# The first weight unit loaded and split in two parts, fewer filler products, and the first column sum one unit later

**Profile.** The page is one execution under the profiler, slowest core; times in us unless marked ns, Lnnn a source line. Parts: engine busy times, 40 slices in busy tenths (PEclk is TensorE's granted clock), DMA queues, the critical chain, the costliest instruction groups (busy, mean ns, idle before and its releaser), DMA issues.

```text
span 2368.9 us, 31351 instructions
## 1 busy us (share of the span) xinstructions
PE 2345.1 (99%) x11094; PEld 1909.5 (81%) x11094; DVE 1312.3 (55%) x1870; ACT 1013.2 (43%) x1514; POOL 156.8 (7%) x137
## 2 busy tenths in 40 slices
PE   9999999999999999999999999999999999999998
PEld 8888888788888788888877778888877768888887
DVE  5444346677666743443364575554258997555424
ACT  4222225777777522232244444333234454433322
POOL 0000002434434000000000000000000000000000
PEclk9999999999999999999999999999999999999999
DMA  4222322222222233332221222333213222333321
GB/s 167 98 97 95 116 87 96 88 95 90 85 91 84 89 98 97 97 103 96 96 99 62 89 89 90 96 97 115 98 36 108 72 72 72 98 98 97 112 98 48
DMA packets 62185, 219.94 MB, mean 93 GB/s; under 512 B 7664, under 2 KB 12272, under 8 KB 62112
## 3 DMA queue, kind: packets, MB, share of 16 engines
q1 hardware_dynamic: 60944, 216.86, 28.0%
q10 hardware_dynamic: 1168, 2.12, 0.3%
HBM read 216.83 MB, written 2.12 MB: 92 GB/s over the span
## 4 chain that ended last, share of the span: by engine, by line
PE 91%; DVE 5%; ACT 2%; issue 2%; DMA 0%; SPq 0%; DVEq 0%; ACTq 0%
PE bank L2020 28%; PE bank L2022 27%; PE bank L2021 27%; DVE wL L2013 1%; PE bank L650 1%; PE bank L622 1%; PE bank L636 0%; PE bank L1109 0%; PE bank L1137 0%; PE bank L2416 0%; PE bank L2415 0%; PE bank L2414 0%; PE bank L1119 0%; DVE L L2112 0%; PE bank L1744 0%
## 5 line engine op out<-in xcount | busy, mean ns | idle before, releaser
L2020 PE MATMUL bank<-H,wH 128*128 128x512 f32 x2996 | 1179.3, 394 | 7.4 <-DVE L L2112 3.6
L2022 PE MATMUL bank<-H,wL 128*128 128x512 f32 x2996 | 1166.6, 389 | 0.0
L2021 PE MATMUL bank<-L,wH 128*128 128x512 f32 x2996 | 1166.4, 389 | 0.0
L2013 DVE TENSOR_TENSOR wL<-raw,wH 128x1024 fp32r<-128x1024 f32 (+1 forms) x359 | 467.2, 1308 | 602.1 <-ACT wH L2008 602.0
L2020 PEld LDWEIGHTS bank<-H,wH 128*128 128x128 f32 x2996 | 562.7, 188 | 133.7 <-issue 10.1
L2022 PEld LDWEIGHTS bank<-H,wL 128*128 128x128 f32 x2996 | 562.4, 188 | 118.7
L2021 PEld LDWEIGHTS bank<-L,wH 128*128 128x128 f32 x2996 | 562.7, 188 | 115.2 <-issue 1.9
L2008 ACT ACTIVATE wH<-raw 128x1024 fp32r<-128x1024 f32 (+1 forms) x359 | 394.4, 1107 | 211.6 <-PE bank L2022 202.5
L2230 ACT ACTIVATE H<-prod 128x512 f32 (+1 forms) x88 | 55.7, 632 | 243.8 <-DVE prod L2295 243.8
L2275 DVE TENSOR_TENSOR gate_s<-bank,rstd 128x512 f32<-128x512 f32 x88 | 60.8, 691 | 107.5 <-PE bank L2022 107.3
L2295 DVE TENSOR_TENSOR prod<-silu_g,bank 128x512 f32<-128x512 f32 x88 | 60.3, 685 | 80.1 <-PE bank L2022 74.0
(11 more groups left out here) (292 smaller groups left out, 1781.3 us busy)
## 6 DMA issues: line engine op xcount, KB each, us to landing
raw<-in_w_ffn_gu SPq DMA_DIRECT2D x88, 512.0 KB, 3.4
raw<-in_w_in SPq DMA_DIRECT2D x56, 512.0 KB, 3.6
raw<-in_w_ffn_down SPq DMA_DIRECT2D x32, 704.0 KB, 4.1
raw<-in_w_up_2a SPq DMA_DIRECT2D x44, 512.0 KB, 3.4
raw<-in_w_up_2b SPq DMA_DIRECT2D x44, 512.0 KB, 3.4
raw<-in_w_in_even SPq DMA_DIRECT2D x24, 512.0 KB, 4.2
raw<-in_w_in_odd SPq DMA_DIRECT2D x24, 512.0 KB, 3.5
raw<-in_w_down_2a SPq DMA_DIRECT2D x16, 704.0 KB, 4.6
```

What stands on the lines that cost most here:

```text
L2013: dve.tensor_tensor(w_l, raw_at(st, j), w_h.bitcast(F32), ALU.subtract).then_inc(S.lo_done, 1)
L2020: pe.matmul(out, w_h, xh[:, k0 + k], start=start and k == ks[0], stop=False)
L2021: pe.matmul(out, w_h, xl[:, k0 + k], start=False, stop=False)
L2022: last = pe.matmul(out, w_l, xh[:, k0 + k], start=False, stop=stop and k == ks[-1])
```

**Starting point.**

| | before |
|---|---|
| median of the timed runs | 2371.12 us |
| profiled execution, whole | 2370.75 us |
| its span in the profile | 2368.9 us |
| matmuls | 11094 |
| TensorE busy | 2345.1 us (99%) |
| VectorE busy | 1312.3 us (55%) |
| ScalarE busy | 1013.2 us (43%) |
| mean DMA rate | 93 GB/s |

**Task.**

```python
def _rmsnorm(x, g):
    y = xf * lax.rsqrt(jnp.mean(xf * xf, axis=-1, keepdims=True) + EPS)
    return (y * g).astype(x.dtype)

def _swiglu(h, w_gu, w_down):
    g, u = jnp.split(h @ w_gu, 2, axis=-1)
    return (jax.nn.silu(g) * u) @ w_down

x = x + FFN_RES * _swiglu(_rmsnorm(x, norm_ffn1[l]), w_ffn1_gu[l], w_ffn1_down[l])
```

**Patch.** Unit 0 is loaded by two transfers of 256 KB, blocks 0 to 3 ahead of x and blocks 4 to 7 where the whole unit was loaded before. Both engines split it in two parts: the first ahead of the work on x, the second where the whole split was. TensorE waits for the first part at block 0 and for the second at block 4. The fillers go from 24 to 16. The column sum of the first feed-forward step stands behind the third unit (j == 2) instead of the second (j == 1).

```diff
+FIRST_K = 4
@@ first_products
-                    if k == 0:
+                    if st is GU1 and k == 0:
+                        pe.wait_ge(S.half_dve, 1)
+                    elif k == (FIRST_K if st is GU1 else 0):
                         pe.wait_ge(S.lo_done, st.done(0, j))
@@ ffn_pe
                 unit_product(pe, st, 0, j, ffn_bank(0, j)[:], (H, L), site.u, True, True)
-                if j == 1:
+                if j == 2 and site.lead == 1:
                     column_sum(pe, c, site.stat_bank, False)
@@ block.sync
             sp.dma_start(cols[:, 0:DT], t["cols"][:, 0:DT]).then_inc(S.gains, 16)
+            sp.dma_start(raw_at(GU1, 0)[:, 0:FIRST_K * P], GU1.dram[0][:, 0:FIRST_K * P]).then_inc(S.gains, 16)
             for n in range(4):
                 sp.dma_start(xT[:, 2 * n:2 * n + 2], t["xT"][:, 2 * n:2 * n + 2]).then_inc(x_loaded[n], 16)
                 if n == 0:
-                    load_unit(sp, GU1, 0, 0)
+                    sp.dma_start(raw_at(GU1, 0)[:, FIRST_K * P:], GU1.dram[0][:, FIRST_K * P:]).then_inc(raw_loaded[0], 16)
@@ block.scalar
-            act.wait_ge(S.gains, 16)
+            act.wait_ge(S.gains, 32)
+            first_k = slice(0, FIRST_K * P)
+            act.activation(split_at(GU1, 0, 0)[0][:, first_k], raw_at(GU1, 0)[:, first_k], ACT.Copy).then_inc(S.half_act, 1)
             act.wait_ge(S.small, MEMSETS)
...
                 if m == 0:
-                    split_hi(act, GU1, 0, 0)
+                    other_k = slice(FIRST_K * P, GU1.K * P)
+                    act.wait_ge(raw_loaded[0], GU1.loaded(0, 0))
+                    act.activation(split_at(GU1, 0, 0)[0][:, other_k], raw_at(GU1, 0)[:, other_k], ACT.Copy)\
+                       .then_inc(S.hi_done, 1)
@@ block.vector
-            dve.wait_ge(S.gains, 16)
+            dve.wait_ge(S.gains, 32)
+
+            def first_lo(ks, hi, hi_count, done):
+                dve.wait_ge(hi, hi_count)
+                w_h, w_l = (w[:, ks] for w in split_at(GU1, 0, 0))
+                dve.tensor_tensor(w_l, raw_at(GU1, 0)[:, ks], w_h.bitcast(F32), ALU.subtract).then_inc(done, 1)
+            first_lo(slice(0, FIRST_K * P), S.half_act, 1, S.half_dve)
             for n in range(DT):
...
                 if n == 1:
-                    split_lo(dve, GU1, 0, 0)
+                    first_lo(slice(FIRST_K * P, GU1.K * P), S.hi_done, GU1.done(0, 0), S.lo_done)
@@ block.tensor
-            keep_busy(pe, 24, 0)
+            keep_busy(pe, 16, 0)
```

More of the change, by code:

```diff
@@ L1949, in build @@
                      " a_ready proj_ev x_upd post_t down_t small out_done acc_done lam_exp held_dve held_pool"
-                     " part_done part_ev part_sq part_sum part_stat part_rs part_rstd part_g part_t part_x")
+                     " part_done part_ev part_sq part_sum part_stat part_rs part_rstd part_g part_t part_x half_act half_dve")
         x_loaded = [ctx.enter_context(nc.semaphore(f"x_loaded{n}")) for n in range(4)]
```

**After the run.** About level: a run takes 0.18% more time than it did.

| | before | after |
|---|---|---|
| median of 22 runs | 2370.67 us | 2374.62 us |
| lowest to highest | 2369.61 to 2372.24 | 2374.11 to 2376.56 |
| profiled execution | 2370.75 us | 2374.42 us |
| its span | 2368.9 us | 2372.6 us |
| matmuls | 11094 | 11078 |

The ratio is 1.0018, with an interval of 1.0012 to 1.0024: 3.9 us slower, 2.8 to 5.7. The interval doesn't reach zero, so that is real, and it is a little under the 4.7 us that I had called distinguishable. The forecast was 2373.6, 2.5 us slower. The median of before is that of 22 runs here, 0.45 us under that of the three runs that the prediction had.

A forecast was written before the change was run, and what follows sets the result against it. TensorE, busy 99% of the span, bounds the kernel. Terms: -0.06 (unit 2), +0.87 (sum on the path), +1.7 (wait for unit (1, 0)), together +2.5 us, giving 2373.6 us; range 2371.2 to 2375.8.

The forecast's parts named there:

- the late x: Rival at the program's start: the added transfer delays x tiles 2 and 3, giving 2374.1 to 2375.2 us; chance 0.12.
- H of tile 2 more than 0.3 us from 8.14: Sign of a wrong forecast: ScalarE's start on H of x tile 2, expected at 8.14 us, moves over 0.3 us.
- The early first product: TensorE's first true product, at the start, comes near 7.7 us, 1.7 earlier; all but 0.06 is lost before unit 2.
- 0.7 us of lead up to unit 1: At TensorE's second unit of products: it starts at 14.27 us, 0.69 earlier than before.
- The column sum on the path: Between units 2 and 3 on TensorE: the moved sum, free before, adds 0.87 us, with bounds 0.45 and 1.02.
- The wait behind it: Ahead of unit (1, 0): TensorE waits 1.7 us more for that unit's low part, which is queued behind the sum's chain.
- a chain of 7.95 us: From the column sum's start through root, gate and unit (1, 0)'s split to its low part's end: 7.95 us.
- x tiles 2 and 3: Loads at the start: these tiles land as before, H starting at 8.14 us; 0 later, with bounds 0 and 0.47.
- The clock: Rival: TensorE falls to 1.2 GHz ahead of unit 2 or (1, 0), or is still slow after fillers; 2376.3 to 2379.0; chance 0.08.
- one wait of 1.82 us that left the clock as it was: Evidence against the clock falling: after 1.82 us of TensorE idle time, products stayed 0.24 us apart.
- nothing later hangs on absolute time: After unit (1, 0): the rest of the program moves as a whole, with no further loss.

**Why the prediction was right, and where it was short.**

*The time.* 2374.62 lies in the range of 2371.2 to 2375.8, 1.0 us above the forecast. Part of that closeness is luck: before's median came down by 0.45 us with more runs, so the loss is 3.9 us where 2.5 was forecast. Of the cases, the forecast and the late x came together, and the prediction's own sign of being wrong, H of tile 2 more than 0.3 us from 8.14, came true (0.70). The range held because it had been drawn to take in the late x; the forecast's own sum left it out.

*The early first product is worth nothing.* Right: foretold at 7.7, measured at 7.54, and its lead was gone by unit 1, since VectorE's queue set both unit 1 and unit 2. I had kept 0.7 us of lead up to unit 1; with x late there was none. The fillers ended at 7.0 and not at 7.7, since TensorE's pace doubled at 5.2 us already; the first product waited for L.

*The column sum on the path.* 0.87 us expected. Without the sum the second product of unit 3 would start 0.23 us behind 27.75, at 27.98; it starts at 28.85, 0.87 later.

*The wait behind it.* The step that carried the argument: a chain of 7.95 us, a wait of 1.7 us. The chain measured 7.95 and TensorE lost 1.65 (34.11, where unit 3 was through, to 35.76). The sum moved alone cost 2.5 us by the medians, where 2.6 were expected, and the split ahead of the root gave 1.7 back. It was shown by moving the sum alone, and by taking the split out from behind the chain.

*x tiles 2 and 3: the term that was mis-sized.* I took 0, with a bound of 0.47, "because the transfers waited for engines and not for issues". They landed 0.70 late in the profiled execution and 0.37 on the mean. The step that failed is "as many bytes, engines full, hence the same landing": with the unit in two transfers the share of busy engines went from 1.02 to 0.99, while the rate fell from 410 to 326 GB/s. A full DMA share doesn't say that bytes move at the same rate. The Trainium skill's advice to batch ("DMA: Bandwidth & Descriptors", Bandwidth) pointed the right way. The fixed 2.0 us of its section Anatomy of one DMA are given there for transfers that GpSimd issues, and these are issued by SyncE; taken as a delay of all behind it, they would have been too much, 0.9 to 1.1 us being what the two transfers cost where nothing else was changed.

*The clock.* In neither of the new waits did it fall: the granted clock is 1.00 from 20 to 22 and from 33 to 36 us in all 14 profiles, and behind the first product of either unit the products of the kernel after are 0.22 to 0.24 us apart. But the evidence that I gave against it, one wait of 1.82 us that left the clock as it was, was too thin: the last section shows the same wait doing the opposite.

*What remains.* The start costs 1.3 us by the medians; the trace accounts for a mean of 0.37 us by x's landing. Some tenths more may be the wait near 1789 us, which the prediction ("nothing later hangs on absolute time") put at nothing: its idle time is 0.42 to 0.93 us in the seven profiles with the fillers of before, and 1.11 to 1.36 in six of the seven others, those with the start of the change and 16 fillers. Without fillers it is 0.22. No run was made to find what sets it, and the rest lies within the interval (0.9997 to 1.0015). It isn't settled.

**What to carry to other kernels.**

A small operation that lies in another wait is free only there; before it is moved, follow what its result releases, with all that stands in the same in-order queues behind the releasing chain, for here the sum's own 0.87 us were a third of its price. An early start of the bounding engine is worth only what the feeding engine's queue lets through, so look first for the engine that has no idle time between the start and the next wait. And a transfer that is cut in two may cost the ones behind it, even if the DMA engines look full both times: 0.9 to 1.1 us with the halves one behind the other, a mean of 0.37 with x between them.

**What the runs showed of the hardware that I had not expected.**

TensorE's clock can fall after an idle time of 1.8 us, in some executions of the same code and not in others. In the kernel after, first profile and second, behind the wait of line 1745 (the granted clock is the third last number):

```profile
1940.00:1950.00 10.00, 8.12 (x36) 1.00 0.00 1
```

```profile
1940.00:1950.00 10.00, 8.17 (x31) 0.83 0.00 0
```

```profile
1943.18 0.88 PE L1745 MATMUL bank<-m_awT,m_v_tok 128*64 128x128 f32 x12 [1.83 <-ACT m_awT L1350]
...
1946.40 0.63 PE L2023 MATMUL bank<-H,wL 128*128 128x512 f32 x1
1946.83 0.63 PE L2021 MATMUL bank<-H,wH 128*128 128x512 f32 x1
```

Products 0.43 us apart in place of 0.23, for about 3 us, which made the execution 1.3 us longer (1.3 to 1.5 in the four). It happened in 4 of 14 profiled executions, of kernels that don't differ there: two of the seven with the fillers of before and two of the seven others. It fits the scatter of up to 2.4 us in the timed runs of the kernel after, though only profiled runs can show it. Once it came at the start: in the second execution with two transfers, behind an idle time of 1.86 us ahead of the first product, the granted clock was 0.82 from 9 to 13 us and 0.51 from 13 to 15, and unit 1 came 1.6 us later than x's landing explains.

The granted clock doesn't show the slow level at the start of the program: it reads 1.00 in every stretch while the fillers, or without them the first products, run at half pace. The pace itself doubled at about 6.9 us before and 5.2 us after, with the same fillers from 1.43 on; over all profiles with fillers it doubled at 4.8 to 6.9 us.
